# RWKV-7 and gated delta-rule loops in float32: the end decay of a chunk as a diagonal in the key transposition, and a third product per doubling level

## Chip, cores and metric

One core of one Trainium2 chip runs the whole program in one launch. The metric is the device time in microseconds, here the median of several executions.

## Reference

The reference is one inference step of a small diffusion backbone in float32: four layers over 128 context and 512 latent tokens (640 in all) of width 1024. Layers 0 and 3 mix the tokens by a bidirectional RWKV-7 scan, layer 1 by attention, layer 2 by a bidirectional gated delta rule; each layer ends with a squared-ReLU MLP. The two scans are what the change touches:

```python
def rwkv7_scan(r, w, k, v, kk, a, s0):
    def step(s, inp):
        r_t, w_t, k_t, v_t, kk_t, a_t = inp
        sa = jnp.einsum('bhvk,bhk->bhv', s, -kk_t)
        s = (s * w_t[:, :, None, :] + sa[..., None] * (kk_t * a_t)[:, :, None, :]
             + v_t[..., None] * k_t[:, :, None, :])
        return s, jnp.einsum('bhvk,bhk->bhv', s, r_t)
...
def gated_delta_chunked(q, k, v, g, beta, s0):
...
    low = jnp.where(strict, jnp.einsum('bhncd,bhnsd->bhncs', kb, k) * decay, 0.0)
    tmat = lax.linalg.triangular_solve(eye + low, jnp.broadcast_to(eye, low.shape),
                                       left_side=True, lower=True)
    u = tmat @ vb
    w = tmat @ (kb * jnp.exp(g)[..., None])
...
    def step(s, inp):
        q_i, k_i, u_i, w_i, qk_i, gl_i = inp
        v_new = u_i - w_i @ s
        o_i = q_i @ s + qk_i @ v_new
        s = s * gl_i[..., None, None] + jnp.einsum('bhcd,bhce->bhde', k_i, v_new)
        return s, o_i
```

Both run over the tokens forwards and backwards with a 64x64 or 128x128 state for each head.

## The kernel before

Every engine has an instruction stream of its own, written out in order, with semaphores between the engines. The engines are TensorE (PE; its weight loads are PEld in the profile), VectorE (DVE), ScalarE (ACT), GpSimd (POOL) and SyncE (SP, transfers).

**RWKV loop** (`rwkv_heads`, run for layers 0 and 3). The 16 heads make eight pairs, a pair has ten chunks of 64 tokens, and a slot takes two chunks in both directions, so that a pair has five slots (0 to 4) and the loop 40. All engines walk through the same list of positions: 50 slots (five before the first and five after the last) of five levels each; q = 5 x slot in pair + level. In slot t three things go on at once: the triangular 64x64 matrices of slot t are inverted by repeated doubling, the products of slot t + 1 are prepared, and the chain of states of slot t - 1 goes on. Prologue steps of the next pair and epilogue steps of the pair before are hung on fixed values of q.

- One doubling level: PE multiplies by the inverse so far (`times_inverse`, L1695, 16 matmuls of 64x64), DVE makes `y` (L2025), PE makes the transposed next inverse (`next_inverse`, L1706), DVE transposes it (L2042), and ACT copies the transposed one (L1617).
- The chain of states: `chain_x` (L1723, L1730), `chain_sa`, `chain_s`, and DVE's `next_state`, which adds the chain's product to the state before (L1933), waits for that sum and multiplies both halves by the decay to the end of the chunk, a column of `dcol` for each direction (L1938). The first step of a pair has no state before and only multiplies.
- `tokens` (L1683) turns the keys and values of a slot to token-major form on PE: each 64x64 block is the stationary operand, and the identity `i64` the moving one.
- POOL makes `lt` and the first inverse of the next slot (L1534, L1538) at level 2, and for the next pair `dcol` (L1518, q = 10), the turned values (L1514, q = 11), the decayed receptance (L1510, q = 7 and 9) and the decayed keys (L1524, two at q = 17). Its Newton steps for the roots (L1486 to L1492) are in its queue too.
- DVE's prologue has wide instructions of 128x640: L1970, L1973, L1977, L1993 (q = 16), L1997 (q = 17). L2003 and L2008 belong to the epilogue, as does PE's spread L1795.

**Delta loop** (`delta_heads`, run once, for layer 2). Four head pairs, five slots each, 20 slots; the same list of positions and the same doubling: `times_inverse` (L3099), `y` (L3469), `next_inverse` (L3110), then DVE's transpose of the product (L3486) into `xx[0]`, and when that is done ACT's copy of the product (L3007) into `xx[1]`. The first inverse of a slot is made by POOL in transposed form, and DVE transposes it at level 4 (L3483). ACT's L3010 copies the last level's product; its L3036 scales the token-major values and keys, on which `products` (L3086) wait. PE's `sums_of` (L3182) and `spread` (L3188) are steps of the prologue and the epilogue. DVE's `next_state` here is one scalar_tensor_tensor of 128x128 for each head and direction (L3316): state times decay plus product.

Of the kernel before, what the change touches and what calls it, by code (L numbers as in the profile page):

```python
# [24 lines left out]
ALU = mybir.AluOpType  # L25
AX = mybir.AxisListType

P = 128
# [8 lines left out]
C = 64  # L37
# [20 lines left out]
NCHUNK = T // C  # L58
# [1293 lines left out]
def rwkv_heads(nc, g, j, low, first_slab, MODS):  # L1352
# [4 lines left out]
             "operands", "rt_ready", "kt_ready", "dcol",   # L1357
             "prod", "masked", "tok_ps", "tok_ready", "lt_ready", "x0t_ready", "x0_copied",
             "y_ps", "y_ready", "xt_ps", "x_copied", "xt_copied",
             "chain_x", "x_out", "chain_sa", "sa_out", "chain_s", "s_sum", "s_ready", "o_ps", "o_out",  # L1360
             "o_sum", "v_guess", "v_root", "y_biased", "y_done", "y_stored", "state_stored:2",
             "m_ps", "m_free", "mod_loaded"]
    with buffers(nc) as (sb, banks), phase(nc, *names) as s:
# [10 lines left out]
        dcol = sb("dcol", 2, 2, NCHUNK)  # L1374
# [40 lines left out]
        with nc.Block() as block:  # L1415
# [55 lines left out]
            def _(pool):  # L1471
# [23 lines left out]
                def prologue(i, q):  # L1495
# [19 lines left out]
                    if q == 10:  # L1515
                        if i >= 2:
                            pool.wait_ge(s["s_ready"], states_by(2 * NGROUP * (i - 1) - 2))
                        nc.gpsimd.tensor_copy(dcol[:, p, :, :], eb[:, :, :, C:C + 1].rearrange("p e u o -> p e (u o)")  # L1518
                                              ).then_inc(s["dcol"], 1)
                    if q == 17:  # L1520
# [128 lines left out]
            def _(pe):  # L1649
# [23 lines left out]
                def tokens(n, m):  # L1673
                    i, sg = divmod(n, NGROUP)
                    p = i % 2
                    pe.wait_ge(s["masked"], 2 * n + m + 1)
                    for e in range(2):
                        at_ = steps_at(e, sg, m)
                        v = vv[:, p, e, :]
                        for q, src in enumerate((bk[:, p, 1, e, :], v, bk[:, p, 0, e, :])):  # L1680
                            for hr in rows:
                                c0 = (3 * e + q) * C
                                last = nc.tensor.matmul(prod_bank[m][hr, c0:c0 + C], src[hr, at_], i64[hr, :], start=True, stop=True)  # L1683
# [215 lines left out]
            def _(dve):  # L1899
# [19 lines left out]
                def next_state(k):  # L1919
# [11 lines left out]
                    summed = c_bank[:, 2 * P:3 * P]  # L1931
                    if before is not None:
                        nc.vector.tensor_tensor(out, summed, before[:, :], ALU.add).then_inc(s["s_sum"], 1)  # L1933
                        dve.wait_ge(s["s_sum"], sums_by(k))
                        summed = out
                    by = [dcol[:, pair % 2, e, steps_at(e, step // 2, step % 2).start // C:][:, 0:1] for e in range(2)]
                    for e in range(2):
                        last = nc.vector.tensor_scalar(out[:, e * C:(e + 1) * C], summed[:, e * C:(e + 1) * C], by[e], None, ALU.mult)  # L1938
# [128 lines left out]


def sums_by(k):

    pair, step = divmod(k, 2 * NGROUP)
    return pair * (2 * NGROUP - 2) + step
# [630 lines left out]
def delta_heads(nc, g):  # L2703
# [6 lines left out]
             "lt_raw", "lt_ready", "x0t_ready", "x0_copied", "y_ps", "y_ready", "xt_ps", "x_copied", "xt_copied",  # L2710
             "chain_y", "tmp_out", "chain_v", "v_new", "chain_s", "s_ready", "o_ps", "o_out",
             "o_sum", "o_squares", "y_guess", "y_root", "z_tanh", "z_ready", "y_half", "y_done", "p_ps", "p_free"]
    with buffers(nc) as (sb, banks), phase(nc, *names) as s:
# [20 lines left out]
        p_bank, y_bank, xt_bank, c_bank, o_bank, *h_bank = banks(7)  # L2734
# [36 lines left out]
        with nc.Block() as block:  # L2771
# [174 lines left out]
            def _(act):  # L2946
# [56 lines left out]
                for t, level, c, q in positions():  # L3003
# [696 lines left out]
```

## Time and profile before

| | |
|---|---|
| median of 3 runs | 5779.91 us (5773.89 to 5789.08) |
| the profiled execution | 5780.33 us, span 5778.4 us |
| mean granted clock of TensorE | 0.927 |
| busy: PE, DVE, ACT, POOL | 88%, 45%, 29%, 10% of the span |
| inverting stretches of the two RWKV loops | 498 to 1168 us and 4475 to 5140 us |
| inverting stretch of the delta loop | 3055 to 3547 us |

Times are microseconds from the start of the span. PE's busy time counts matmuls whose ends are modelled, and the weight loads (PEld) overlap them. The granted clock is a share of full speed, so 1.00 and 0.50 are the two levels. The remaining time belongs to the projections, the attention layer and the MLPs, which the change leaves alone.

### The profile page before, as it was taken

To read this page: it belongs to the slowest core of one execution; us is meant where nothing else is said; L and a number is where in the kernel's file an instruction comes from. 1 tells how busy PE (TensorE), PEld (TensorE's weight loads), DVE (VectorE), ACT (ScalarE), POOL (GpSimd) and SP (SyncE) were. 2 spreads that over 40 slices of the span, in tenths; PEclk is the share of its full clock that TensorE was granted. 3 is DMA by queue.
4 is the path that set the end of the run, shared out by engine and by line. 5 is a ranking of instruction groups with operands and counts; after the bars stand their busy time and mean duration, and the time that the engine had idled before them with its cause. 6 is when DMAs were issued, how large, how long until landed. Compare 5 with 4: busy or idle time off the path is not lost. (4 is left out here: it accounts for less than half of the span.)

```text
span 5778.4 us, 132403 instructions
## 1 busy us (share of the span) xinstructions
PE 5059.4 (88%) x58464; PEld 4554.8 (79%) x58464; DVE 2608.5 (45%) x4834; ACT 1664.2 (29%) x3367; POOL 586.4 (10%) x1105
## 2 busy tenths in 40 slices
PE   6897999969997888998977887899878999978997
PEld 2686887869997678997876676899767788778997
DVE  0514666634333464333325644433362666644333
ACT  1222323232223453222322222322232332323222
POOL 0002333200000000000002221000001333310000
PEclk8997999989998899999988877999988999989998
DMA  9571000012211201220321111122022000011221
GB/s 379 204 280 50 15 25 26 6 60 88 73 66 44 52 31 56 77 73 30 123 94 48 42 36 63 59 73 80 30 100 74 17 22 25 15 57 59 73 76 44
DMA packets 99209, 410.86 MB, mean 71 GB/s; under 512 B 18091, under 2 KB 33835, under 8 KB 68974
## 3 DMA queue, kind: packets, MB, share of 16 engines
q1 hardware_dynamic: 87158, 376.71, 18.9%
q10 hardware_dynamic: 11520, 26.22, 1.2%
q8 instruction: 437, 7.16, 0.5%
q14 instruction: 94, 0.77, 0.0%
HBM read 358.20 MB, written 39.44 MB: 69 GB/s over the span
## 5 line engine op out<-in xcount | busy, mean ns | idle before, releaser
L377 PE MATMUL bank<-src_hi,ring_hi 128*128 128x320 f32 x4032 | 937.2, 314 | 156.7 <-DVE ring_lo L358 59.8
L377 PE MATMUL bank<-src_lo,ring_hi 128*128 128x320 f32 x4032 | 928.2, 312 | 0.0
L377 PE MATMUL bank<-src_hi,ring_lo 128*128 128x320 f32 x4032 | 926.9, 311 | 0.0
L377 PEld LDWEIGHTS bank<-src_hi,ring_hi 128*128 128x128 f32 x4032 | 681.3, 191 | 184.0 <-issue 174.0
L377 PEld LDWEIGHTS bank<-src_lo,ring_hi 128*128 128x128 f32 x4032 | 683.8, 190 | 0.0
L377 PEld LDWEIGHTS bank<-src_hi,ring_lo 128*128 128x128 f32 x4032 | 682.7, 190 | 0.0
L718 ACT ACTIVATE stage<-bank 128x320 f32<-128x320 f32 x512 | 196.1, 435 | 1444.9 <-PE bank L377 1444.9
L369 DVE TENSOR_TENSOR ring_lo<-ring,ring_hi 128x2048 fp32r<-128x2048 f32 x178 | 407.6, 2290 | 408.5 <-ACT ring_hi L365 407.6
L377 PE MATMUL bank<-hidden_hi,ring_hi 128*128 128x320 f32 x2048 | 473.4, 313 | 0.0
L377 PE MATMUL bank<-hidden_lo,ring_hi 128*128 128x320 f32 x2048 | 471.2, 312 | 0.0
L377 PE MATMUL bank<-hidden_hi,ring_lo 128*128 128x320 f32 x2048 | 470.5, 311 | 0.0
L762 DVE TENSOR_TENSOR delta<-delta,stage 128x640 f32<-128x640 f32 x128 | 105.7, 826 | 664.4 <-ACT stage L718 664.4
L377 PEld LDWEIGHTS bank<-hidden_lo,ring_hi 128*128 128x128 f32 x2048 | 346.8, 190 | 0.0
L377 PEld LDWEIGHTS bank<-hidden_hi,ring_lo 128*128 128x128 f32 x2048 | 346.5, 190 | 0.0
L377 PEld LDWEIGHTS bank<-hidden_hi,ring_hi 128*128 128x128 f32 x2048 | 346.5, 190 | 0.0
L365 ACT CAST ring_hi<-ring 128x2048 fp32r<-128x2048 f32 x178 | 339.6, 1908 | 14.5 <-ACT stage L2563 4.5
L1617 ACT COPY h<-bank 128x256 f32<-128x256 f32 x320 | 119.3, 373 | 760.1 <-DVE h L2042 760.1
L1695 PEld LDWEIGHTS bank<-h 64*64 64x64 f32 x6400 | 220.6, 136 | 135.7 <-DVE h L2042 77.4
L1706 PE MATMUL bank<-h,y 64*64 64x64 f32 x6400 | 270.7, 224 | 57.0 <-DVE y L2025 52.1
L757 DVE TENSOR_TENSOR stage<-stage 128x640 f32<-128x640 f32 x128 | 105.7, 826 | 457.1 <-ACT stage L718 457.1
L1695 PE MATMUL bank<-h 64*64 64x64 f32 x6400 | 273.8, 225 | 27.3 <-DVE h L2042 27.2
L1706 PEld LDWEIGHTS bank<-h,y 64*64 64x64 f32 x6400 | 222.2, 136 | 85.7 <-DVE y L2025 85.4
(402 smaller groups left out, 7784.4 us busy)
## 6 DMA issues: line engine op xcount, KB each, us to landing
ring<-w_mlp SPq DMA_DIRECT2D x128, 1024.0 KB, 4.9
mod_ring<-w_mod SPq DMA_DIRECT2D x48, 2048.0 KB, 9.6
ring<-rw_wrkv SPq DMA_DIRECT2D x22, 1024.0 KB, 6.4
rkv<-stage ACTq DMA_DIRECT2D x48, 320.0 KB, 2.2
ring<-dn_win SPq DMA_DIRECT2D x15, 1024.0 KB, 5.1
r_k<-rkv SPq DMA_DIRECT2D x32, 320.0 KB, 3.5
dn_proj<-stage ACTq DMA_DIRECT2D x32, 320.0 KB, 2.2
src<-mixed SPq DMA_DIRECT2D x24, 320.0 KB, 7.4
```

What stands on the lines that cost most here:

```text
L365: self.nc.scalar.copy(self.hi[:, n % 2], self.raw[:, n % 2]).then_inc(self.s["wh_ready"], 1)
L369: self.nc.vector.tensor_tensor(self.lo[:, n % 2], self.raw[:, n % 2], self.hi[:, n % 2].bitcast(F32), ALU.subtract).then_inc(self.s["wl_re ...
L377: last = self.nc.tensor.matmul(acc[h][:, 0:HALF], wt[:, n % 2, k, m * P:(m + 1) * P], x[:, k, h * HALF:(h + 1) * HALF], start=first and q ...
L718: last = nc.scalar.activation(stage[:, u % 2, h * HALF:(h + 1) * HALF], acc[u % DEEP][h][:, 0:HALF], ACT.Relu if u < NB else ACT.Copy)
L757: link(nc.vector.tensor_tensor(row, row, row, ALU.mult))
L762: nc.vector.tensor_tensor(delta[:, u - NB, :], delta[:, u - NB, :], row, ALU.add).then_inc(s["added"], 1)
L1617: nc.scalar.copy(flat(xx[:, level % 2, 1, :, :]), four(xt_bank)).then_inc(s["xt_copied"], 1)
L1695: last = nc.tensor.matmul(y_bank[hr, u * C:(u + 1) * C], lt[hr, t % 2, u, :], x[hr, 0, u, :], start=True, stop=True)
L1706: last = nc.tensor.matmul(xt_bank[hr, u * C:(u + 1) * C], y[hr, u, :], x[hr, 1, u, :], start=True, stop=True)
```

## The change

In the RWKV loop POOL, at q = 10, waits for `dcol` and makes from it a table `dmat` of ten 64x64 diagonals for each direction (the identity with its columns times the end decay of a chunk): two multiplies of 128x640 for each pair. `tokens` takes the chunk's diagonal in place of the identity for the two kinds of keys, and the identity for the values; it waits for `dmat` at the first slot of a pair. The keys that enter `chain_s` so hold the end decay already, and `next_state` becomes state before times `dcol` plus product, one scalar_tensor_tensor of 128x64 for each direction, or one copy of 128x128 in a pair's first step. The semaphore of the sum goes.

In the delta loop DVE's two transposes go. PE makes the untransposed next inverse as well (16 matmuls of 64x64 into a bank of its own, ahead of the 16 of the transposed one) at levels 0 to 3, and at level 4 the untransposed first inverse of the next slot, by the identity (`first_inverse`). ACT copies each of these: first `xx[0]`, then `xx[1]`, and the first inverse ahead of its other work of level 4. That is 1600 matmuls and 100 copies more.

```diff
...
@@ -1371,7 +1371,7 @@
         gate, bon = sb("gate", 2, T), sb("bon", 2, T)
         tok = sb("tok", 3, 2, 6 * C)
         tt, y, xs, sa, state = sb("tt", 2, 4, C), sb("y", 4, C), sb("xs", 2 * C), sb("sa", 2 * C), sb("state", 2 * C)
-        dcol = sb("dcol", 2, 2, NCHUNK)
+        dcol, dmat = sb("dcol", 2, 2, NCHUNK), sb("dmat", 2, 2, NCHUNK, C)
         nk, nkr, nv, nvr = sb("nk", 10), sb("nkr", 10), sb("nv", 10), sb("nvr", 10)
         newton_k, newton_v = sb("newton_k", 2, 10), sb("newton_v", 2, 10)
         wide = sb("wide", 10, C)
@@ -1517,6 +1517,11 @@
                             pool.wait_ge(s["s_ready"], states_by(2 * NGROUP * (i - 1) - 2))
                         nc.gpsimd.tensor_copy(dcol[:, p, :, :], eb[:, :, :, C:C + 1].rearrange("p e u o -> p e (u o)")
                                               ).then_inc(s["dcol"], 1)
+                        pool.wait_ge(s["dcol"], i + 1)
+                        for e in range(2):
+                            last = nc.gpsimd.tensor_tensor(dmat[:, p, e, :, :], i64.unsqueeze(1).to_broadcast([P, NCHUNK, C]),
+                                                           dcol[:, p, e, :].unsqueeze(2).to_broadcast([P, NCHUNK, C]), ALU.mult)
+                        last.then_inc(s["dmat"], 1)
                     if q == 17:
                         pool.wait_ge(s["keys_added"], i + 1)
                         for e in range(2):
@@ -1674,13 +1679,15 @@
                     i, sg = divmod(n, NGROUP)
                     p = i % 2
                     pe.wait_ge(s["masked"], 2 * n + m + 1)
+                    if sg == 0 and m == 0:
+                        pe.wait_ge(s["dmat"], i + 1)
                     for e in range(2):
                         at_ = steps_at(e, sg, m)
-                        v = vv[:, p, e, :]
-                        for q, src in enumerate((bk[:, p, 1, e, :], v, bk[:, p, 0, e, :])):
+                        ends = dmat[:, p, e, at_.start // C, :]
+                        for q, (src, by) in enumerate(((bk[:, p, 1, e, :], ends), (vv[:, p, e, :], i64), (bk[:, p, 0, e, :], ends))):
                             for hr in rows:
                                 c0 = (3 * e + q) * C
-                                last = nc.tensor.matmul(prod_bank[m][hr, c0:c0 + C], src[hr, at_], i64[hr, :], start=True, stop=True)
+                                last = nc.tensor.matmul(prod_bank[m][hr, c0:c0 + C], src[hr, at_], by[hr, :], start=True, stop=True)
                     last.then_inc(s["tok_ps"], 1)
 
                 def times_inverse(t, level):
@@ -1928,14 +1935,14 @@
                         dve.wait_ge(s["dcol"], pair + 1)
                     if step == 2:
                         dve.wait_ge(s["in_loaded"][pair % 2], 48 * (pair // 2 + 1))
-                    summed = c_bank[:, 2 * P:3 * P]
-                    if before is not None:
-                        nc.vector.tensor_tensor(out, summed, before[:, :], ALU.add).then_inc(s["s_sum"], 1)
-                        dve.wait_ge(s["s_sum"], sums_by(k))
-                        summed = out
-                    by = [dcol[:, pair % 2, e, steps_at(e, step // 2, step % 2).start // C:][:, 0:1] for e in range(2)]
-                    for e in range(2):
-                        last = nc.vector.tensor_scalar(out[:, e * C:(e + 1) * C], summed[:, e * C:(e + 1) * C], by[e], None, ALU.mult)
+                    added = c_bank[:, 2 * P:3 * P]
+                    if before is None:
+                        last = nc.vector.tensor_copy(out, added)
+                    else:
+                        for e in range(2):
+                            u, half_ = steps_at(e, step // 2, step % 2).start // C, slice(e * C, (e + 1) * C)
+                            last = nc.vector.scalar_tensor_tensor(out[:, half_], before[:, half_], dcol[:, pair % 2, e, u:u + 1],
+                                                                  added[:, half_], ALU.mult, ALU.add)
                     last.then_inc(s["s_ready"], 1)
 
                 def guess(out, sums, done, n):
...
@@ -2731,7 +2732,7 @@
         qk = spare[:, 0:1536].rearrange("p (r u c) -> p r u c", r=3, u=4)
         kdec = spare[:, 1536:2560].rearrange("p (r u c) -> p r u c", r=2, u=4)
         vtok = spare[:, 2560:3584].rearrange("p (r u c) -> p r u c", r=2, u=4)
-        p_bank, y_bank, xt_bank, c_bank, o_bank, *h_bank = banks(7)
+        p_bank, y_bank, x_bank, xt_bank, c_bank, o_bank, *h_bank = banks(8)
 
         rows = [slice(0, C), slice(C, P)]
         i64, flip = table[:, TD_I64:TD_I64 + C], table[:, TD_J64:TD_J64 + P]
@@ -3001,9 +3002,14 @@
                 act.wait_ge(s["consts"], 32)
                 first_tap(0, 0)
                 for t, level, c, q in positions():
+                    if level == LEVELS - 1 and prepares(t):
+                        act.wait_ge(s["x0_ps"], t + 2)
+                        nc.scalar.copy(flat(x0[:, 0, :, :]), four(x_bank)).then_inc(s["x0_copied"], 1)
                     if inverts(t):
                         if level < LEVELS - 1:
-                            act.wait_ge(s["x_copied"], (LEVELS - 1) * t + level + 1)
+                            act.wait_ge(s["x_ps"], (LEVELS - 1) * t + level + 1)
+                            nc.scalar.copy(flat(xx[:, level % 2, 0, :, :]), four(x_bank)).then_inc(s["x_copied"], 1)
+                            act.wait_ge(s["xt_ps"], LEVELS * t + level + 1)
                             nc.scalar.copy(flat(xx[:, level % 2, 1, :, :]), four(xt_bank)).then_inc(s["xt_copied"], 1)
                         else:
                             act.wait_ge(s["xt_ps"], LEVELS * t + level + 1)
@@ -3087,6 +3093,13 @@
                                                             q[:, hh, :] if part else keys(n, hh, m, e), start=True, stop=True)
                     last.then_inc(s["p_ps"], 1)
 
+                def first_inverse(n):
+                    pe.wait_ge(s["x0t_ready"], n + 1)
+                    for u in range(4):
+                        for hr in rows:
+                            last = nc.tensor.matmul(x_bank[hr, u * C:(u + 1) * C], x0[hr, 1, u, :], i64[hr, :], start=True, stop=True)
+                    last.then_inc(s["x0_ps"], 1)
+
                 def times_inverse(t, level):
                     if level == 0:
                         pe.wait_ge(s["x0_copied"], t + 1)
@@ -3105,6 +3118,12 @@
                     if t or level:
                         pe.wait_ge(s["xt_copied"], LEVELS * t + level)
                     x = x_in(level)
+                    if level < LEVELS - 1:
+                        for u in range(4):
+                            for hr in rows:
+                                last = nc.tensor.matmul(x_bank[hr, u * C:(u + 1) * C], x[hr, 1, u, :], y[hr, u, :],
+                                                        start=True, stop=True)
+                        last.then_inc(s["x_ps"], 1)
                     for u in range(4):
                         for hr in rows:
                             last = nc.tensor.matmul(xt_bank[hr, u * C:(u + 1) * C], y[hr, u, :], x[hr, 1, u, :],
@@ -3241,6 +3260,8 @@
                     if level == 3 and chains(t):
                         chain_y(t - 1, 1)
                     if level == 4:
+                        if prepares(t):
+                            first_inverse(t + 1)
                         if chains(t):
                             chain_v(t - 1, 1)
@@ -3478,12 +3499,6 @@
                             next_state(n, 0)
                     if level == 1 and prepares(t):
                         mask_products(t + 1)
-                    if level == LEVELS - 1 and prepares(t):
-                        dve.wait_ge(s["x0t_ready"], t + 2)
-                        nc.vector.transpose(flat(x0[:, 0, :, :]), flat(x0[:, 1, :, :])).then_inc(s["x0_copied"], 1)
-                    if level < LEVELS - 1 and inverts(t):
-                        dve.wait_ge(s["xt_ps"], LEVELS * t + level + 1)
-                        nc.vector.transpose(flat(xx[:, level % 2, 0, :, :]), four(xt_bank)).then_inc(s["x_copied"], 1)
                     if c + 1 < DN_PAIRS:
                         prologue(c + 1, c, q)
                     if c >= 1:
```

## Rows read from the trace of the kernel before

**Rows 1.** Windows of the second RWKV loop and the delta loop: busy time by engine, PEclk.
```profile
core 0: us, PE busy (x) PEld busy (x) DVE busy (x) ACT busy (x) POOL busy (x), PEclk, DMA share, GB/s
3055.00:3547.00 492.00, 401.98 (x5993) 345.23 (x5990) 265.60 (x650) 134.82 (x412) 117.92 (x264) 0.84 0.14 36
4475.00:5140.00 665.00, 616.76 (x14716) 534.39 (x14716) 431.35 (x1010) 197.56 (x515) 198.87 (x330) 0.99 0.06 19
3112.00:3173.00 61.00, 50.32 (x884) 42.74 (x884) 33.85 (x96) 15.73 (x54) 14.16 (x35) 1.00 0.17 38
3382.00:3402.00 20.00, 17.90 (x185) 15.63 (x184) 6.67 (x22) 3.10 (x11) 7.85 (x25) 0.50 0.02 6
```

**Rows 2.** Instructions by line: count, duration min/median/max in ns, first and last start.
```profile
L1938 DVE TENSOR_SCALAR state<-state,dcol x224: 241/254/1573, 547.3 to 5145.0; 128x64 f32<-128x64 f32 x112
...
L1933 DVE TENSOR_TENSOR state<-bank,state x96: 274/292/292, 553.5 to 5144.5; 128x128 f32<-128x128 f32 x96
...
L3316 DVE SCALAR_TENSOR_TENSOR state<-state,el,bank x112: 338/343/349, 3116.7 to 3559.0; 128x128 f32<-128x128 f32 x112
...
L1524 POOL TENSOR_TENSOR bt_kt<-bt_kt,gc x32: 1526/1536/2115, 485.1 to 5046.6; 128x640 f32<-128x640 f32 x32
...
L3486 DVE STREAM_TRANSPOSE xx<-bank x80: 449/450/452, 3058.8 to 3544.3; 128x256 f32<-128x256 f32 x80
```

**Rows 3.** Timeline, second RWKV loop, slot 3 level 2: start, duration, engine, [idle <-releaser].
```profile
4874.09 3.03 POOL L1524 TENSOR_TENSOR bt_kt<-bt_kt,gc 128x640 f32<-128x640 f32 x2 [1.18 <-DVE bs L1993]
...
4874.58 2.59 DVE L1938 TENSOR_SCALAR state<-state,dcol 128x64 f32<-128x64 f32 x2
...
4875.71 0.71 PE L1795 MATMUL bank<-const,wide 128*128 128x128 f32 x4
...
4877.46 0.43 DVE L2008 SCALAR_TENSOR_TENSOR cent<-cent,hcols,bank 128x256 f32<-128x256 f32 x1
...
4877.58 0.68 PE L1695 MATMUL bank<-h 64*64 64x64 f32 x16 [1.16 <-DVE h L2042]
4877.82 0.87 DVE L1997 SCALAR_TENSOR_TENSOR bs<-r_k,hcols,bs 128x640 f32<-128x640 f32 x1
...
4878.61 0.41 DVE L2025 TENSOR_TENSOR y<-bank,table 128x256 f32<-128x256 f32 x1
```

**Rows 4.** Timeline, same loop: state updates in slots 2, 3 and 4.
```profile
4848.04 0.70 DVE L1938 TENSOR_SCALAR sout<-sout,dcol 128x64 f32<-128x64 f32 x2
...
4848.85 0.34 PEld L1723 LDWEIGHTS bank<-tok,h 64*64 64x64 f32 x8 [0.40 <-issue]
...
4867.15 0.45 PE L1723 MATMUL bank<-tok,h 64*64 64x64 f32 x8 [0.77 <-DVE state L1938]
...
4892.11 0.29 DVE L1933 TENSOR_TENSOR state<-bank,state 128x128 f32<-128x128 f32 x1
4892.44 0.42 DVE L1938 TENSOR_SCALAR state<-state,dcol 128x64 f32<-128x64 f32 x2
```

**Rows 5.** Timeline, same loop, prologue ahead of the first slot.
```profile
4462.60 2.26 DVE L1997 SCALAR_TENSOR_TENSOR bs<-r_k,hcols,bs 128x640 f32<-128x640 f32 x1
4462.64 3.60 POOL L1524 TENSOR_TENSOR bt_kt<-bt_kt,gc 128x640 f32<-128x640 f32 x2 [3.92 <-DVE bs L1993]
```

**Rows 6.** Timeline, same loop, POOL's next `lt` after `dcol` and `v_turned` in slot 2.
```profile
4939.09 0.73 POOL L1534 TENSOR_TENSOR h<-h,table 128x256 f32<-128x256 f32 x1 [5.07 <-DVE h L1907]
```

**Rows 7.** Waits of PE in the delta loop: us in total, times, longest.
```profile
PE bank L3099 <- DVE xx L3486: 41.0, 65, 1.6
...
PE bank L3110 <- DVE y L3469: 14.2, 13, 2.1
```

**Rows 8.** Timeline, delta loop: a level at full clock, a product at half clock.
```profile
3213.68 1.12 PE L3110 MATMUL bank<-xx,y 64*64 64x64 f32 x16 [1.07 <-DVE y L3469]
...
3289.00 0.37 ACT L3007 COPY xx<-bank 128x256 f32<-128x256 f32 x1 [3.85 <-DVE xx L3486]
3289.02 0.54 PEld L3099 LDWEIGHTS bank<-xx,lt 64*64 64x64 f32 x16 [0.76 <-DVE xx L3486]
3289.02 0.68 PE L3099 MATMUL bank<-xx,lt 64*64 64x64 f32 x16 [0.62 <-DVE xx L3486]
```

More of the change, by code:

```diff
@@ L1356, in rwkv_heads @@
              "decay_in", "decay_inv", "key_gain", "icl_plus", "keys", "keys_added", "bonus_in",
-             "operands", "rt_ready", "kt_ready", "dcol",
+             "operands", "rt_ready", "kt_ready", "dcol", "dmat",
              "prod", "masked", "tok_ps", "tok_ready", "lt_ready", "x0t_ready", "x0_copied",
              "y_ps", "y_ready", "xt_ps", "x_copied", "xt_copied",
-             "chain_x", "x_out", "chain_sa", "sa_out", "chain_s", "s_sum", "s_ready", "o_ps", "o_out",
+             "chain_x", "x_out", "chain_sa", "sa_out", "chain_s", "s_ready", "o_ps", "o_out",
              "o_sum", "v_guess", "v_root", "y_biased", "y_done", "y_stored", "state_stored:2",
@@ L2066, in states_by @@
     return pair * (2 * NGROUP - 1) + min(step + 1, 2 * NGROUP - 1)
-def sums_by(k):
-    pair, step = divmod(k, 2 * NGROUP)
-    return pair * (2 * NGROUP - 2) + step
 KEYS = P + T
@@ L2709, in delta_heads @@
              "k_turned", "v_turned", "q_decayed",
-             "lt_raw", "lt_ready", "x0t_ready", "x0_copied", "y_ps", "y_ready", "xt_ps", "x_copied", "xt_copied",
+             "lt_raw", "lt_ready", "x0t_ready", "x0_ps", "x0_copied", "y_ps", "y_ready", "x_ps", "xt_ps", "x_copied", "xt_copied",
              "chain_y", "tmp_out", "chain_v", "v_new", "chain_s", "s_ready", "o_ps", "o_out",
```

## Prediction, made before the changed kernel was timed

> **What bounds the kernel now.** TensorE (PE) is busy for most of the span in the page's first part, so little is won that PE doesn't feel. I went on to the windows of the loops that the change touches [rows 1]. The reader is to see that the two kinds differ. In the second RWKV loop's inverting stretch (the first reads alike) PE is busy 616.76 of 665 us at a granted clock of 0.99: only some 48 us of holes can be won there. The delta loop has PE busy 401.98 of 492 us, a share of 0.82, at a mean clock of 0.84. One part of it ran wholly at 1.00, another wholly at 0.50 [rows 1]. If only these two levels occur (2.4 and 1.2 GHz), 0.84 means that 0.32 of 492, about 157 us, ran at half clock. Next I read durations by line [rows 2], then the timeline where an edited instruction stands right ahead of a PE wait [rows 3 to 6], then the delta loop's waits and the timeline of its levels [rows 7, 8].
>
> **RWKV: the state update.** It was an add (0.292), a wait on its own result, and two tensor_scalar (0.254 each) [rows 2]. Undisturbed, the add starts at 4892.11 and the pair ends at 4892.86 [rows 4]: 0.75 us, the pair overlapping a little (0.42). Afterwards it is two scalar_tensor_tensor of 128x64 with one input in PSUM. The trace has none of that width. The delta loop has the form at twice the width, 0.343 [rows 2], and the same width in another form takes 0.254. Two of them pipelined lie between 0.42 (two tensor_scalar) and 0.61 (two of the wide ones less that overlap); I take 0.49, nearer the first since the width is the same. That saves about 0.25 us (0.14 to 0.33). Three places turn it into time:
>
> - *Blocked update, once per pair.* In [rows 3] GpSimd (POOL) runs its two L1524 from 4874.09 to 4877.12, and the two L1938 beside them take 2.59 instead of 0.42. PE then waits 1.16 us for the transpose queued behind them. L1933, the add, has one input in PSUM and was never over 0.292 [rows 2], so I let the new form pass POOL unhindered. Then the transpose, which needs only PE's product, ends near 4875.6. L1795 ends at 4876.42, L2008 follows it to about 4876.9. L1997 has SBUF inputs and still waits for POOL until 4877.12, and `y` comes some 0.9 after that with a hand-over, about 4877.9, instead of 4878.61: 0.71 us won, not the whole 2.1. This 2.59 us occurs in six pairs of each loop: 12 x 0.71 = 8.5. In one pair more of each loop it is 3.06, and PE waits longer; I take 1.7 each, 3.4.
> - *Step 1, in slot 2.* L1938 takes 0.70, and PE's load for L1723 stands idle for 0.40 behind it [rows 4]. Less a normal hand-over of 0.05: 0.35 x 12 = 4.2.
> - *The update in slot 3.* PE idles 0.77 for the state [rows 4], so all of the 0.25 counts: x 14 = 3.5. In slot 4, and at the other levels, PE has work of its own when the state arrives: nothing.
>
> The Trainium skill speaks for the first of these: "SBUF — State Buffer", section "Who interferes with whom", says that a DVE instruction with at most one SBUF input leaves alone the port that it shares with POOL, while SBUF-to-SBUF tensor_scalar locks it. The trace agrees (0.292 at most for L1933, 1.573 for L1938); the sum stands on the rows alone.
>
> **RWKV: the diagonal.** PE has the same 24 matmuls in `tokens`; only the table that they multiply by is another: nothing. Its new wait on `dmat` is first met in the next pair's slots, over five levels after POOL made it: free. POOL gets two 128x640 multiplies per pair at q = 10. By L1524 they take 1.54 each [rows 2], 3.1 together. Behind them queue `v_turned`, the Newton steps, L1524 and the `lt` of the next slot. In the steady state POOL idles 5.07 us before that `lt` [rows 6], so 3.1 fit; that is the cover, and without it each pair would pay up to 3.1. DVE's L1970 stands beside them and can be blocked by half a POOL instruction or so, 0.75 a pair, where DVE has about as much slack before `y`: 0 to 10 us over 14 pairs, I take 1.
>
> In the prologue ahead of the first slot there is no cover: DVE's chain to L1997 is the path, and beside two such POOL multiplies (3.60) L1997 took 2.26 instead of 0.87 [rows 3, 5], 1.4 for each. Two more of them cost 2.8 a loop: +5.6 (0 if they meet a pause).
>
> RWKV: -8.5 - 3.4 - 4.2 - 3.5 + 1 + 5.6 = **-13** (-20 to -3).
>
> **Delta: three products a level.** Before, the next x came from one PE product (L3110) and DVE's transpose of it; now PE makes both, and ScalarE (ACT) copies both.
>
> - *The chain of a level.* From L3110's start to the next L3099: 0.68 of product, the transpose 0.45 [rows 2] and two hand-overs of about 0.05, so 1.23 us; in [rows 8] L3099 idled 0.62 for them. After: the first product 0.68, ACT's copy 0.37, two hand-overs: 1.15. Meanwhile PE issues the second set: two sets of loads at 0.54 are 1.08, just under. So -0.08 at full clock. At half clock a set is modelled at 1.12 [rows 8], its loads by the same ratio at 0.89; two are 1.78, against 1.12 + 0.55 = 1.67 before: +0.11. L3099 waits for the transpose 65 times, 41.0 us in all [rows 7]; where PE comes late for another reason nothing is won. About 45 x -0.08 + 8 x 0.11 = -3.
> - *Levels where PE has other work in that gap* (the sums and the spread, 15 of 80): half of the 0.54 has no cover, +4.
> - *`first_inverse`, 20 sets at level 4*: the gap there covers about 0.2 of the 0.54. +0.33 in 12 slots, +0.8 in four at half clock, none where `y` is late anyway: +7.
> - *DVE loses 100 transposes of 0.45.* L3110 waits for `y` in 13 places, 14.2 us [rows 7], where DVE had a prologue step queued ahead of it. About 15 x 0.45 = -7.
> - *ACT gets 100 copies of 0.37*. It has idled 3.85 before its copy in [rows 8], so it is there in time; what is queued behind (L3036, on which products wait) comes 0.06 later: +1.
>
> That is +2 at the clock as it was (+20 with no slack anywhere, -8 with all of it).
>
> *The clock.* The second set stands where PE idled, and the level of the clock may go with that. All of the half-clock stretches would be worth at most 157 x 0.82 x (1 - 0.68/1.12) = 51 us [rows 1, 8]. I let a third of it come back, some six tenths of that on the path: -10 (0 to -40).
>
> Delta: +2 - 10 = **-8** (-40 to +20).
>
> A rule of the Trainium skill speaks against this part: "VectorE: DVE Perf Modes", section "Rules for kernel authors", holds the DVE transpose for the fastest for 32x32 blocks within a bank. By duration the rows agree: 0.45 on DVE against 0.54 of loads and a copy of 0.37. By it this part would only cost, which is the third rival.
>
> **The sum.** -13 - 8 = -21 from the profiled execution's 5780.3 us (span 5778.4 and 1.9 outside it; the median of the runs shown, 5779.9, is the same for this purpose): about **5760 us**. Some 17 us, 0.3%, is what a measurement of this kernel can tell from no change, so the forecast lies just beyond it.
>
> **Rivals.**
> 1. *The delta loop gets most of its clock back.* For it: the added matmuls stand exactly in the holes. Against it: the longest hole in [rows 7], 2.1 us for `y`, stays. Then -13 + 2 - 40 = -51: 5729. The Trainium skill's "TensorE: Matmul & The Clock Gate", section "Part 1: The HAM clock gate", says that idle gaps throttle the array and steady work keeps it fast; [rows 1] don't contradict it. Chance 0.15.
> 2. *The RWKV gain is eaten by POOL, and delta comes out even.* The diagonal blocks L1970 in every pair (+8 instead of +1) and the clock stays. For it: L1997 in [rows 5], and that PE has only 48 us of holes. Then -13 + 7 + 2 = -4: 5776. Chance 0.26.
> 3. *TensorE becomes the bound of the delta loop, which gets slower.* This is decided by the time from L3110's first product to the next L3099: if a set costs its modelled 0.68, two make 1.36, beyond the 1.23 of before. Then 65 x 0.13 = 8, fifteen levels x 0.54 = 8, `first_inverse` 13 in full, nothing back from `y`, and some 5 more at half clock: +34 - 13: 5801. For it: the share of 0.82 would rise to about 0.92, with 1600 matmuls more. Against it: loads paced at 0.54 [rows 8]. Chance 0.07.
>
> The forecast itself has 0.52, with an own range of 5745 to 5772. Eight times in ten I expect 5736 to 5786: half of rival 1 and the slow one are left out. Faster by over 0.3% (under 5763): 0.15 and three quarters of 0.52, 0.55 with a little of rival 2. Slower by over 0.3%: 0.07. Same: 0.38.
>
> **What the profile after would show.** The state update beside L1524 at about 0.5 and not 2.6, the transpose of that level two microseconds earlier, `y` some 0.7 earlier; the first `dmat` of each loop beside a DVE chain 2.8 longer. In the delta loop L3099 starts 1.15 after the products do and waits for ACT in place of DVE; PE's share is over 0.9 and the mean clock over 0.84. The prediction is wrong if the new update is slowed beside POOL (8 us less won), if `dmat` holds DVE in every pair, if ACT reaches the first copy late, or if the delta loop's clock moves far.

## The result, and the profile after

The changed kernel takes 5718.61 us (median of 4 runs, 5712.09 to 5723.63), beside it the kernel before 5783.33 us. The ratio is 0.9889, with a 95% interval of 0.9871 to 0.9907: some 64 us faster (54 to 75), where 21 were forecast. The time lies 17 us below the range. The direction was right, the size was not.

The windows of the changed kernel answer to [rows 1]; they are the first RWKV loop, the delta loop and the second RWKV loop, each from the first to the last `times_inverse`:

```profile
core 0: us, PE busy (x) PEld busy (x) DVE busy (x) ACT busy (x) POOL busy (x), PEclk, DMA share, GB/s
504.90:1155.80 650.90, 612.31 (x14691) 532.53 (x14692) 397.41 (x938) 198.09 (x515) 221.11 (x344) 0.99 0.06 19
3043.20:3485.90 442.70, 397.99 (x7556) 349.58 (x7558) 225.71 (x549) 170.87 (x511) 120.74 (x264) 0.96 0.16 40
4419.90:5070.80 650.90, 612.04 (x14690) 532.46 (x14691) 397.56 (x938) 197.97 (x515) 221.11 (x344) 0.99 0.06 19
```

The delta loop's stretch fell from 491.1 to 442.7 us. It has 1600 matmuls more, and yet PE is busy for less time, 398 us against 402, because its clock rose from 0.84 to 0.96. Summed over the trace's clock records, half clock fell from 156 to 37 us in it ((1 - PEclk) x 2 x window gives the same within its rounding). The RWKV stretches fell from 669.3 and 663.5 to 650.9 each.

The new state update, by line in the changed kernel (it answers to L1938 and L1933 of [rows 2]), and the diagonal's multiplies:

```profile
L1944 DVE SCALAR_TENSOR_TENSOR state<-state,dcol,bank x192: 265/275/282, 554.6 to 5076.5; 128x64 f32<-128x64 f32 x192
```

```profile
L1522 POOL TENSOR_TENSOR dmat<-table,dcol x32: 1257/1260/1835, 485.2 to 4954.2; 128x640 f32<-128x640 f32 x32
```

None of the 192 updates took over 0.282 us, where one of before took 1.573. The place of [rows 3] in the timeline of the changed kernel shows one of them right beside POOL:

```profile
4810.64 3.04 POOL L1529 TENSOR_TENSOR bt_kt<-bt_kt,gc 128x640 f32<-128x640 f32 x2 [0.91 <-DVE bs L2000]
4810.81 0.47 DVE L1944 SCALAR_TENSOR_TENSOR state<-state,dcol,bank 128x64 f32<-128x64 f32 x2
...
4811.68 0.45 DVE L2049 STREAM_TRANSPOSE h<-bank 128x256 f32<-128x256 f32 x1 [0.40 <-PE bank L1713]
...
4812.90 0.68 PE L1702 MATMUL bank<-h 64*64 64x64 f32 x16
...
4813.41 0.95 DVE L2004 SCALAR_TENSOR_TENSOR bs<-r_k,hcols,bs 128x640 f32<-128x640 f32 x1
...
4814.29 0.41 DVE L2032 TENSOR_TENSOR y<-bank,table 128x256 f32<-128x256 f32 x1
```

The update takes 0.47 and not 2.59, the transpose waits for PE alone, and L1702 follows L1802 without a hole. L2004 (L1997 before) still meets POOL, which ends at 4813.68, but needs only 0.68 beyond that. From `y` to `y` this level is 0.87 us shorter than before, in the same six pairs of each loop; 0.71 was forecast.

The prologue ahead of the first slot of the second loop answers to [rows 5], with the diagonal in it:

```profile
4400.05 3.52 POOL L1522 TENSOR_TENSOR dmat<-table,dcol 128x640 f32<-128x640 f32 x2
...
4400.58 1.88 DVE L1984 SCALAR_TENSOR_TENSOR bt_kt<-bt_kt,kk 128x640 f32<-128x640 f32 x1
4402.38 1.88 DVE L1972 TENSOR_TENSOR at_rt<-kk,decays 128x640 f32<-128x640 f32 x1
...
4407.13 2.26 DVE L2004 SCALAR_TENSOR_TENSOR bs<-r_k,hcols,bs 128x640 f32<-128x640 f32 x1
```

Two of DVE's wide instructions run beside the diagonals at 1.88 each; in the kernel before the same two took 1.33 and 0.81. L2004 takes 2.26 as it did before. The prologue grew from 48.9 to 51.0 us in the second loop and from 49.0 to 50.7 in the first.

In the delta loop a level at full clock, and the waits of PE, answer to [rows 8] and [rows 7]:

```profile
3221.07 0.68 PE L3124 MATMUL bank<-y,x 64*64 64x64 f32 x16
...
3221.59 0.63 PE L3129 MATMUL bank<-x,y 64*64 64x64 f32 x16
3221.80 0.37 ACT L3011 COPY xx<-bank 128x256 f32<-128x256 f32 x1 [6.56 <-PE bank L3124]
...
3222.23 0.68 PE L3112 MATMUL bank<-xx,lt 64*64 64x64 f32 x16
```

```profile
PE bank L3092 <- ACT h L3042: 26.1, 18, 1.7
PE bank L3124 <- DVE y L3490: 6.8, 9, 1.8
...
PE bank L3112 <- ACT x L3007: 0.7, 2, 0.5
```

From the first product to the next `times_inverse` (L3112) it is 1.16 us, 1.15 as forecast; the two sets and L3112 follow one another without a hole. The 41.0 us that `times_inverse` waited for the transpose are gone, and the wait for `y` fell from 14.2 us in 13 places to 6.8 in 9. What is left is the wait of the products (L3092) for ACT, 26.1 us, which the change doesn't touch (23.7 us in the kernel before).

### The profile page after: what moved, and what is told of

It reads as the page before. It is cut to its first block and busy times, and to the rows that moved or that the text cites. A ratio compares the mean times of both kernels' runs of the same rounds, so it can differ in the third digit from the quotient of the medians.

```text
span 5710.0 us, 135507 instructions
## 1 busy us (share of the span) xinstructions
PE 5040.2 (88%) x60064; PEld 4550.9 (80%) x60064; DVE 2504.8 (44%) x4590; ACT 1700.6 (30%) x3467; POOL 641.0 (11%) x1137
## 5 line engine op out<-in xcount | busy, mean ns | idle before, releaser
L1702 PEld LDWEIGHTS bank<-h 64*64 64x64 f32 x6400 | 218.7, 134 | 114.4 <-issue 57.0
L1702 PE MATMUL bank<-h 64*64 64x64 f32 x6400 | 271.6, 224 | 9.0 <-DVE h L2049 8.8
```

The lines of the kernel that those rows point to most:

```text
L1702: last = nc.tensor.matmul(y_bank[hr, u * C:(u + 1) * C], lt[hr, t % 2, u, :], x[hr, 0, u, :], start=True, stop=True)
```

## The experiments

"Half clock" below is the sum of the trace's clock records at 0.50 in the stretch; "stretch" runs from the first to the last `times_inverse`.

**The RWKV half alone** (`rwkv_heads` of the changed kernel, `delta_heads` of the one before).

> The RWKV half of the change alone; the delta loop is that of the kernel before. Theory: the two halves are independent, so this takes what the RWKV loops show in the trace of the changed kernel: 12.5 us less in the second loop's inverting stretch, 2 us more in its prologue, about the same in the first loop plus 6 us there from a shorter stretch at half clock at its start. Together -21 (if that stretch of the first loop is chance) to -27 us: about 5756 to 5762, and the delta loop between 485 and 497 us. Rival (the size of the forecast): -13 us, 5770, the rest coming only together with the delta half.

Measured: 5757.2 us, ratio 0.9958 (0.9943 to 0.9974), -24 us. The delta stretch is 490.9 us with 156 at half clock, as before within 0.2 us. The RWKV stretches differ by their clock alone:

```profile
504.40:1152.50 648.10, 609.57 (x14692) 530.32 (x14692) 397.28 (x938) 197.75 (x515) 220.74 (x344) 1.00 0.06 19
3037.70:3528.50 490.80, 400.98 (x5972) 344.50 (x5974) 264.58 (x648) 134.54 (x411) 118.10 (x265) 0.84 0.14 36
4457.90:5113.90 656.00, 617.63 (x14692) 536.46 (x14692) 397.23 (x938) 198.10 (x515) 220.80 (x344) 0.98 0.06 19
```

So the delta loop doesn't feel the RWKV half, and that half is worth 24 us (15 to 33), where 13 were forecast.

**The delta half alone** (the other way round).

> The delta half alone; the RWKV loops are those of the kernel before. Theory: the delta loop's inverting stretch falls from 491 to about 443 us as in the changed kernel, with some 38 us instead of 157 at half clock: -48 us, about 5735 in all. Rival: part of it hung on when the loop begins against the clock's changes, so it takes 455 to 480 us and the total is 5750 or more.

Measured: 5733.7 us, ratio 0.9911 (0.9894 to 0.9927), -52 us. The stretch is 448.9 us with 53 at half clock:

```profile
3059.50:3508.40 448.90, 403.78 (x7556) 355.33 (x7558) 225.24 (x549) 170.97 (x511) 120.06 (x264) 0.94 0.16 40
```

The theory holds in the main: the rival asked for 455 or more. The code of the loop is that of the changed kernel, and 16 us more at half clock make it 6.2 us longer than there. The gains of the two halves, 24 and 52 us, add up to more than the 64 of the whole; their intervals leave room for that.

**Added matmuls without the shorter chain.** The kernel before, with a `fill` of the same size behind the transposed product and at level 4 (there by the identity), into a bank that nothing reads:

```diff
+                    if level < LEVELS - 1:
+                        fill(x[:, 1], y)
...
+                        if prepares(t):
+                            fill(table[:, TD_I64:TD_I64 + C].unsqueeze(1).to_broadcast([P, 4, C]),
+                                 table[:, TD_I64:TD_I64 + C].unsqueeze(1).to_broadcast([P, 4, C]))
```

> The kernel before, whose delta loop issues the 1600 added matmuls into a bank that nothing reads, behind the transposed product and at level 4; VectorE still transposes, the chain of a level is as long as before. The results are those of the kernel before. Theory 1 (work in the idle gaps keeps TensorE's clock up): the half-clock time falls from 157 us to under 70, and the stretch of 491 us to 445 to 460; total -35 to -45, 5738 to 5748. Theory 2 (the shorter chain and VectorE's freed queue made the gaps go, and the clock followed): the half-clock time stays over 130, the stretch is 488 to 500, total 5780 to 5790.

Measured: 5745.4 us, ratio 0.9931 (0.9914 to 0.9947), -40 us; the stretch is 466.9 us, 72 of it at half clock. Its window and the wait for the transpose (L3104 is `times_inverse` here):

```profile
3054.60:3521.50 466.90, 412.67 (x7556) 363.92 (x7558) 265.13 (x648) 134.58 (x411) 118.04 (x265) 0.92 0.15 38
```

```profile
PE bank L3104 <- DVE xx L3496: 7.9, 21, 1.2
```

Matmuls whose product is thrown away make the kernel 40 us faster (31 to 50). That is theory 1, though the half clock is just over its 70 us and the stretch 7 us longer than it expected. In the profiled executions the stretch is 24 us shorter than before and the RWKV loops, whose code is the same, 11 us, as they had less half clock at their starts; so 24 us are what the trace shows for the added matmuls.

**The shorter chain without the added matmuls.** The delta half, with ACT copying the transposed product twice, so that the transposition of the inverse is left out:

```diff
-                            act.wait_ge(s["x_ps"], (LEVELS - 1) * t + level + 1)
-                            nc.scalar.copy(flat(xx[:, level % 2, 0, :, :]), four(x_bank)).then_inc(s["x_copied"], 1)
                             act.wait_ge(s["xt_ps"], LEVELS * t + level + 1)
+                            nc.scalar.copy(flat(xx[:, level % 2, 0, :, :]), four(xt_bank)).then_inc(s["x_copied"], 1)
```

> The delta half without its added matmuls: ScalarE copies the transposed product twice and copies the first inverse as it stands, so the transposition of the inverse is left out; VectorE transposes nothing and the chain of a level is the short one. Theory 1 (filled gaps): TensorE's gaps stay, half-clock time 130 us or more, stretch 475 to 490 (0.08 a level and what VectorE's earlier y gives), total 5765 to 5780. Theory 2 (shorter chain): half-clock time under 70, stretch 435 to 450, total 5730 to 5745.

Measured: 5751.5 us, ratio 0.9948 (0.9932 to 0.9965), -30 us; the stretch is 463.9 us, 120 at half clock. Neither theory foresaw this pair of numbers:

```profile
3050.10:3514.00 463.90, 388.73 (x5972) 332.78 (x5974) 224.72 (x549) 162.69 (x511) 119.75 (x265) 0.87 0.15 38
```

```profile
PE bank L3103 <- ACT xx L3010: 30.7, 65, 0.5
```

PE still waits at 65 places, 30.7 us, and most of the half clock stays, as theory 1 has it. But the short chain and DVE's freed queue are worth more than its 0.08 a level: 50 levels, from `y` to `y`, ran at full clock here and in the kernel before, and they are 7.3 us shorter in all, some 0.15 each.

**Without `first_inverse`** (DVE transposes the first inverse again).

> The changed kernel without first_inverse: VectorE transposes the first inverse at level 4 as before; the 1280 products of levels 0 to 3 stay. Theory (first_inverse costs its uncovered part): by the level 4 of the changed kernel, 0.16 us longer where both kernels ran at full clock, the stretch of the delta loop gets 2 to 3 us shorter, 440 us. Rival (its 320 matmuls are part of what keeps the clock up): the half-clock time rises from 37 us to 55 or more and the stretch to 448 or more.

Measured: 5722.0 us, ratio to before 0.9904 (0.9881 to 0.9927), not to be told from the changed kernel's. The stretch is 450.5 us with 62 at half clock, which meets the numbers of the rival. But the 76 levels that ran at full clock in both kernels are together 1.9 us shorter, as the theory has it. Whether the added half clock is the lost matmuls' doing stays open: the changed delta code itself ran with 27, 37 and 53 us of it.

**The products behind two chain steps** (from the changed kernel):

```diff
                     if level == 1:
-                        if prepares(t):
-                            products(t + 1)
                         if chains(t):
                             chain_v(t - 1, 0)
                             outputs_before(t - 1, 0)
+                        if prepares(t):
+                            products(t + 1)
```

> The changed kernel with PE's products of the next slot moved behind chain_v and outputs_before at level 1 of the delta loop. In the changed kernel they wait 18 times, 26.1 us in all, for ScalarE's scaling of the token values. Theory (the wait is on the path and the two moved steps cover it): the wait nearly goes, the stretch falls from 443 to 415 to 425 us, with less time at half clock still; total -18 to -28 against the changed kernel, about 5692 to 5700. Rival (the products' masks come later, and token_keys, the lt and the first inverse of the next slot then wait): 440 us or more, no gain.

Measured: 5695.3 us, ratio to before 0.9851 (0.9834 to 0.9868). The stretch is 420.0 us, and the wait is 4.6 us in 4 places instead of 26.1 in 18, as the theory has it:

```profile
PE bank L3092 <- ACT h L3042: 4.6, 4, 1.3
```

```profile
502.70:1150.90 648.20, 609.57 (x14691) 530.28 (x14692) 397.45 (x938) 197.86 (x515) 221.11 (x344) 1.00 0.06 19
3042.80:3462.90 420.10, 393.73 (x7556) 346.25 (x7558) 226.59 (x549) 170.97 (x511) 121.19 (x264) 0.96 0.16 42
...
507.90:528.40 20.50, 18.46 (x402) 15.27 (x402) 11.99 (x24) 6.04 (x15) 12.29 (x21) 1.00 0.01 2
```

**A third instruction in the RWKV state update** (from the changed kernel):

```diff
+                        nc.vector.tensor_copy(third[:, :], added[:, 0:C])
                         for e in range(2):
```

> The changed kernel whose RWKV state update has a third instruction again, a copy of half the product from PSUM to a tile that nothing reads, ahead of the two new ones; no instruction of it has two SBUF inputs. Theory 1 (the RWKV gain came mostly from the update no longer waiting for GpSimd): the 0.87 us at slot 3 level 2 in six pairs and the 3 us in the first pair stay, only the 0.25 us in slots 2 and 3 go, some 3 to 5 us a loop; the second loop's stretch is 654 to 656 us instead of 651. Theory 2 (it came from an update that is shorter everywhere): all goes, the stretch is back at 660 to 663.

Measured: 5719.7 us, ratio to before 0.9895 (0.9871 to 0.9919). Both RWKV stretches are 649.1 us at full clock throughout, 1 us over the 648.1 that the changed code takes at full clock (first loop of the RWKV half alone).

```profile
3045.60:3484.10 438.50, 393.58 (x7556) 345.19 (x7558) 225.54 (x549) 170.61 (x511) 120.49 (x264) 0.97 0.16 40
4423.80:5072.90 649.10, 609.37 (x14691) 530.21 (x14692) 405.42 (x1000) 197.65 (x515) 221.58 (x344) 1.00 0.06 19
```

From `y` to `y` the level beside POOL keeps its 0.88 us in the six pairs and its 3 us in the first; the updates in slots 2 to 4 lose 0.13 of what they had won. Both theories expected a longer stretch (654 to 656, 660 to 663); the third instruction made the update only 0.13 longer, half of the 0.26 that it had won, so the stretch hardly grew. The part that stays, 0.88 in six pairs and some 3 us in the first, is over 8 us a loop. So most of the RWKV gain comes from the update that POOL no longer holds up; that it has become shorter is the smaller part.

**The first pair's diagonals later** (besides the products), behind its decayed keys:

```diff
                     if q == 10:
...
-                        pool.wait_ge(s["dcol"], i + 1)
...
+                    if q == (18 if i == 0 else 10):
+                        pool.wait_ge(s["dcol"], i + 1)
+                        for e in range(2):
+                            last = nc.gpsimd.tensor_tensor(dmat[:, p, e, :, :], i64.unsqueeze(1).to_broadcast([P, NCHUNK, C]),
...
```

> As e6, and besides GpSimd makes the first pair's diagonals after its decayed keys (q = 18) and not at q = 10; the other pairs' stay. Theory (in the prologue ahead of the first slot the diagonal multiplies hold up VectorE's wide instructions, and after L1524 they meet only VectorE instructions with an input in PSUM): the time from the start of the RWKV function to its first slot falls by 2 us in each loop, from 50.7 and 51.0 to about 48.9; total -4 against e6. Rival (tokens or lt of the first slot then wait for the diagonal): it stays or grows.

Measured: 5696.7 us, ratio to before 0.9846 (0.9828 to 0.9863), in all no different from the run without it. The prologues are 48.9 and 48.8 us, as the theory has it. But the first RWKV loop had 20.5 us at half clock that the other run did not have (in the second loop it was the other way round, 6.8 against 20.5), and the delta loop 58 instead of 34:

```profile
504.10:1160.60 656.50, 617.91 (x14693) 536.61 (x14692) 397.30 (x938) 198.06 (x515) 220.78 (x344) 0.98 0.06 19
...
509.80:530.30 20.50, 18.91 (x220) 14.42 (x218) 5.76 (x13) 4.55 (x10) 8.00 (x16) 0.50 0.01 2
3052.80:3480.70 427.90, 402.63 (x7556) 354.68 (x7558) 226.56 (x549) 170.61 (x511) 120.32 (x264) 0.93 0.16 41
...
3192.70:3202.80 10.10, 8.86 (x78) 7.89 (x76) 4.60 (x10) 1.13 (x3) 6.08 (x19) 0.50 0.07 26
```

The two runs have the same RWKV loop, and 20.5 us at half clock make it 656.5 - 648.2 = 8.3 us longer: **0.40 us for each us at half clock**. The stretch at half clock did 220 matmuls where the other run's did 402. Ahead of such a fall stands, in this run's timeline:

```profile
3188.93 2.39 PE L3202 MATMUL bank<-const,sq 128*128 128x1 f32 x20
3191.26 0.68 PE L3113 MATMUL bank<-xx,lt 64*64 64x64 f32 x16
...
3194.11 1.12 PE L3130 MATMUL bank<-xx,y 64*64 64x64 f32 x16 [1.24 <-DVE y L3491]
```

The clock falls at 3192.7 without a long hole in the records ahead of it; what PE did were the sums of squares (L3202), matmuls into one column. Seven of the eight falls left inside this loop lie so: each begins while such sums run or at most 1.5 us after their end.

**Wider sums.** As the last one, with 64 columns in the sums of both loops, of which only the first one or two are wanted:

```diff
-        last = nc.tensor.matmul(sum_ps[:, n:n + 1], x[:, a, b * P:(b + 1) * P], g.const[:, K_ONE:K_ONE + 1],
+        last = nc.tensor.matmul(p_bank[:, n:n + C], x[:, a, b * P:(b + 1) * P], g.const[:, K_ONE:K_ONE + C],
```

> As e8, and the sums of squares of both loops (matmuls of a 128x128 block by one or two columns of ones) take 64 columns: the wanted columns first, the others repeated, each next block's overwriting what is too much. The number of instructions and the weight loads stay. Seen in the traces: nearly each fall to half clock that is left in the loops follows these sums, with no hole in PE's records. Theory (they are busy by the records and yet do not hold the clock; wider ones do): half-clock time under 20 us in the delta loop (58 in e8, 34 in e6) and none in the RWKV loops' stretches (20.5 and 6.8 in e8), stretches 648 and 648, the delta loop 404.6 + 0.4 x what is left + up to 5 for the wider matmuls: 405 to 415; total 5676 to 5688. Rival (the falls have another cause, such as the hole for y ahead of them): half-clock times as in e6 and e8, total 5690 to 5705.

Measured: 5677.1 us, ratio to before 0.9819 (0.9806 to 0.9833). Half clock is 3 us in the delta loop and none in the RWKV loops:

```profile
503.20:1152.00 648.80, 610.23 (x14691) 530.27 (x14692) 397.31 (x938) 197.74 (x515) 220.76 (x344) 1.00 0.06 19
3046.60:3455.80 409.20, 381.58 (x7556) 334.28 (x7558) 227.13 (x549) 170.37 (x511) 122.00 (x264) 1.00 0.17 43
4391.40:5040.00 648.60, 610.06 (x14689) 530.22 (x14690) 397.34 (x938) 197.66 (x515) 220.81 (x344) 1.00 0.06 19
```

For the delta loop the theory holds. The RWKV loops say nothing on the sums: two runs with narrow ones (without `first_inverse`, and with the third instruction) had no half clock there either. The wider sums themselves cost little. The first line is a level with sums in the run with the products late, the second is the same level here; both ran at full clock:

```profile
3201.18:3205.92 4.74, 4.74 (x88) 4.48 (x90) 2.58 (x9) 2.13 (x8) 0.00 (x0) 1.00 0.02 5
3198.85:3203.65 4.80, 4.80 (x89) 4.49 (x91) 2.58 (x10) 2.13 (x8) 0.00 (x0) 1.00 0.02 5
```

This is the fastest version found, some 104 us under the kernel before.

**Wider sums in the kernel before**, nothing else.

> The kernel before with the 64 columns in the sums of squares and nothing else. If the sums were the main cause of the half clock already before, the delta loop's half-clock time falls from 156 us to under 60 and its stretch from 491 to 455 or less, and the change's products would not have been needed for the clock; total under 5745. If the holes for the transposes were the main cause, as the run with added matmuls alone has it, half-clock time stays over 100 us, the stretch at 470 or more; total 5755 to 5775.

Measured: 5745.0 us, ratio 0.9935 (0.992 to 0.995), -38 us; the stretch is 474.8 us, 103 at half clock. The half clock and the stretch just meet the second case; the total lies between the two. A third of the half clock went with the wider sums. Of the whole 156 us, 72 stayed when the holes were filled and the sums left narrow, so both take part; that the remaining two thirds here are the holes' alone is not shown.

```profile
3050.20:3525.00 474.80, 379.97 (x5972) 323.63 (x5974) 264.37 (x648) 134.86 (x411) 118.48 (x265) 0.89 0.15 37
```

## Why the prediction was wrong

With 0.40 us a us, measured on the RWKV loop, the delta stretch can be split, as an estimate, into the half clock's price and the rest:

| kernel | stretch | half clock | its price | rest |
|---|---|---|---|---|
| before | 491.1 | 156 | 62.6 | 428.5 |
| RWKV half alone (same delta code) | 490.9 | 156 | 62.5 | 428.4 |
| changed | 442.7 | 37 | 15.0 | 427.7 |
| delta half alone | 448.9 | 53 | 21.4 | 427.5 |
| third instruction (same delta code) | 438.5 | 27 | 10.9 | 427.6 |
| added matmuls, long chain | 466.9 | 72 | 28.7 | 438.2 |
| short chain, no added matmuls | 463.9 | 120 | 48.2 | 415.7 |
| no `first_inverse` | 450.5 | 62 | 25.0 | 425.5 |
| products late | 420.0 | 34 | 13.7 | 406.3 |
| products and diagonals late | 427.8 | 58 | 23.2 | 404.6 |
| that and wider sums | 409.2 | 3 | 1.2 | 408.0 |
| before, wider sums | 474.8 | 103 | 41.3 | 433.5 |

The rest is 427.5 to 427.7 for the three kernels with the changed delta code, which ran 27 to 53 us at half clock, so 0.40 fits them. Elsewhere it is too high. The two kernels with late products and narrow sums have one delta code, and 7.8 us for 23.7 are 0.33; the pairs that differ by the wider sums give 0.34 (18.6 for 55.0) and 0.31 (16.3 for 53.2). So a us at half clock cost 0.31 to 0.41 us in this loop, the 156 us of the kernel before 48 to 64, and rests of rows with very different half clock compare only to within some 10 us. No price is needed for the levels, from `y` to `y`, that ran at full clock in both of two kernels; the account below goes by them where the table can't decide.

- **The step that failed: "I let a third of it come back, some six tenths of that on the path: -10".** The clock's share of the change is 62.6 - 15.0 = 47.6 us by the table, and 37 at the lowest price. Three quarters of the half clock went (156 to 37), and each us of it cost 0.31 to 0.41 and not 0.39 x 0.82 x 0.6 = 0.19. The prediction gave no row for either reduction, and the added sets stood in the holes that PE had at 65 of 80 levels. It went the way of the first rival, which had the mechanism, the place and nearly the size (-40) at a chance of 0.15. The run with useless matmuls shows it by itself: with the long chain left as it was, half clock fell from 156 to 72 us and the stretch by 24 us. The Trainium skill's "TensorE: Matmul & The Clock Gate", section "Part 1: The HAM clock gate", agrees in so far as idle gaps lower the clock. The sums show that a hole in the records isn't needed for a fall.
- **Delta at the clock as it was: +2 forecast, a few us of gain measured.** The table has -1 (428.5 to 427.6), with 0.31 as the price it would be -12; the 54 of 99 levels that ran at full clock in both kernels are together 4.5 us shorter in the changed one. The terms in it, by such levels, scaled to all 99 as an estimate: the added sets cost 6 to 9 us (3.5 us in 56 levels for the useless ones, 6.0 in 63 for the changed kernel against the short chain without them), where +4 and +7 were put; the shorter chain and DVE's freed queue give 10 to 14 (7.3 in 50), where -3 and -7 were put. Levels at full clock in both kernels mostly are 0.08 shorter, as worked out; level 4 is 0.16 longer with `first_inverse`, the levels in which PE has a prologue or epilogue step such as the spread (L3207) behind the products 0.42 to 0.47. PE is not the bound that the third rival feared: 1.16, not 1.36. By duration the rows agree with the Trainium skill's rule in "VectorE: DVE Perf Modes", section "Rules for kernel authors" (0.45 for the transpose, 0.54 of loads and a copy of 0.37 in its place); but the level's chain, 1.23 before and 1.16 now, is not that sum of durations, so the part did not "only cost".
- **RWKV: -13 forecast; -24 (15 to 33) for that half alone, 19 to 22 by its stretches and prologues.** At equal clock a stretch is 11.6 us shorter: the old code takes 661.0 with 3.4 us at half clock (first loop of the run with added matmuls), 659.7 without, the new one 648.1. By its places: the blocked level 0.87 and not 0.71; the first pair, put at 1.7 a loop, 3.05 in the second loop; step 1 about 0.40 and not 0.35; slot 3 0.26 as forecast; the diagonal in the steady state nothing, as its multiplies took 1.26 and L1970 was never late. That makes some 12 a loop against 9.3, and a part of the 3.05 is the half clock that followed that hole. The prologue's +2 is the +2.8 of the forecast, a little smaller and at other instructions than L1997 (above), and avoidable, as the later diagonals show. The Trainium skill's rule in "SBUF — State Buffer", section "Who interferes with whom", held for the form chosen: at most 0.282 beside POOL.
- **The profiles' 68 us** contain 5 to 6 more from the first RWKV loop's start, which ran 20.5 us at half clock in the profile of before and 6.8 in that of after. Runs of equal RWKV code show 0, 7 and 20 us there, so that is not the change's. The three stretches and the prologues alone would make 76; 5 us of the difference were lost ahead of the first RWKV loop, in code that is the same.
- **The second rival** (POOL eats the RWKV gain) fell: no level of the steady state got longer by the diagonal.

What stays open is how much of the clock's recovery comes from the products of levels 0 to 3 and how much from `first_inverse`; and why equal code has different half-clock times in the delta loop, 27 to 53 us, and different prices for them.

## What to carry to other kernels

Where a stretch runs below full clock, price all of its half-clock time first (here 0.31 to 0.41 us for each) and ask of an edit whether it fills or closes the holes ahead of the falls; that term can outweigh everything that is counted in instructions. Added work on an engine that waits can be more than free: the 1600 matmuls cost some 6 to 9 us at equal clock, and useless ones in the same holes shortened the stretch by 24 us. And read where a fall begins: where the records show no hole there, look at what kind of instruction stood ahead of it.

## What the runs showed of the hardware

- At half clock 0.40 us of each us was lost in the RWKV loop (8.3 us for 20.5) and 0.31 to 0.41 in the delta loop (6.2 us for 16.0, 7.8 for 23.7, 16.3 for 53.2).
- In the delta loop the clock fell to half behind matmuls of one column that fill PE's records: with the sums widened it kept 3 us at half clock instead of 58, and 103 instead of 156 in the kernel before. At full clock a level with the wider sums took 0.05 to 0.06 us more (4.80 against 4.74), and there are nine such levels.
- A scalar_tensor_tensor of 128x64 with one PSUM input took 0.275 us and two of them 0.47, beside POOL's multiplies or not.
